# A decoder layer on one core: where the weight-block sums for the MLP are copied and added

**Profile.** The page is one execution under the profiler, slowest core; times in us unless marked ns, Lnnn a source line. Parts: engine busy times, 40 slices in busy tenths (PEclk is TensorE's granted clock), DMA queues, the critical chain, the costliest instruction groups (busy, mean ns, idle before and its releaser), DMA issues. The chain is left out here.

```text
span 678.8 us, 14055 instructions
## 1 busy us (share of the span) xinstructions
PE 667.7 (98%) x5515; PEld 642.8 (95%) x5515; DVE 406.4 (60%) x778; ACT 328.7 (48%) x666; POOL 304.7 (45%) x374
## 2 busy tenths in 40 slices
PE   8999999999999999999989999999999999999996
PEld 5999999999998689999989999999999999999995
DVE  7756656486663645769885653745545537455346
ACT  6766666777655424546363523425325234253122
POOL 4556244454364224325793533534434334243317
PEclk9999999999999999999989999999999999999999
DMA  6457553564739924422739976848755335242003
GB/s 228 153 182 233 147 156 90 129 169 135 202 101 357 352 72 147 153 63 96 203 91 310 248 202 186 230 144 210 226 165 167 105 125 157 92 155 64 1 1 132
DMA packets 57431, 108.28 MB, mean 160 GB/s; under 512 B 6164, under 2 KB 21556, under 8 KB 56598
## 3 DMA queue, kind: packets, MB, share of 16 engines
q1 hardware_dynamic: 46022, 90.90, 39.9%
q0 software_dynamic: 4480, 12.59, 10.9%
q10 hardware_dynamic: 6864, 3.90, 1.9%
HBM read 101.76 MB, written 30.77 MB: 195 GB/s over the span
## 5 line engine op out<-in xcount | busy, mean ns | idle before, releaser
L806 POOL TENSOR_TENSOR w_lo<-w_raw,w_hi 128x256 fp32r<-128x256 f32 x144 | 123.0, 894 | 146.7 <-ACT w_hi L935 146.6
L2014 PE MATMUL acc<-h_hi,w_hi 128*128 128x288 f32 (+1 forms) x416 | 128.8, 310 | 1.1 <-DVE h_lo L1411 0.4
L2014 PE MATMUL acc<-h_lo,w_hi 128*128 128x288 f32 (+1 forms) x416 | 119.6, 288 | 0.0
L2014 PE MATMUL acc<-h_hi,w_lo 128*128 128x288 f32 (+1 forms) x416 | 119.6, 287 | 0.0
L1951 DVE TENSOR_TENSOR res<-res,acc 128x256 f32<-128x256 f32 x96 | 37.7, 434 | 76.0 <-PE acc L2413 76.0
L2014 PEld LDWEIGHTS acc<-h_hi,w_hi 128*128 128x128 f32 x416 | 78.6, 189 | 3.3 <-DVE h_lo L1411 1.8
L2413 PE MATMUL acc<-m_hi,w_lo 128*128 128x256 f32 (+1 forms) x384 | 79.2, 287 | 0.0
L2413 PE MATMUL acc<-m_hi,w_hi 128*128 128x256 f32 (+1 forms) x384 | 79.1, 287 | 0.0
L2413 PE MATMUL acc<-m_lo,w_hi 128*128 128x256 f32 (+1 forms) x384 | 79.1, 287 | 0.0
L2014 PEld LDWEIGHTS acc<-h_lo,w_hi 128*128 128x128 f32 x416 | 78.6, 189 | 0.3
L2014 PEld LDWEIGHTS acc<-h_hi,w_lo 128*128 128x128 f32 x416 | 78.2, 188 | 0.0
(11 more groups left out here) (425 smaller groups left out, 1928.4 us busy)
## 6 DMA issues: line engine op xcount, KB each, us to landing
w_raw<-weights SPq DMA_DIRECT2D x42, 512.0 KB, 3.5
block_sums<-weights SPq DMA_DIRECT2D x24, 512.0 KB, 5.2
raw_a<-weights SPq DMA_DIRECT2D x28, 256.0 KB, 4.6
block_sums<-weights POOLq DMA_DIRECT2D x12, 512.0 KB, 7.5
block_sums<-block_sums POOLq DMA_DIRECT2D x12, 512.0 KB, 6.6
raw_b<-weights SPq DMA_DIRECT2D x24, 256.0 KB, 4.9
raw_c<-weights SPq DMA_DIRECT2D x22, 256.0 KB, 3.3
w_raw<-weights SPq DMA_DIRECT2D x18, 256.0 KB, 3.2
```

The source lines that it names most:

```text
L806: op = pool.tensor_tensor(w_lo[:, slot, part], w_raw[:, stage, part], w_hi[:, slot, part].bitcast(F32), ALU.subtract)
L2014: mm = pe.matmul(out, w[:, slot, cols(k)], x[:, ks[k], halves(hf)], start=(fresh and k == 0 and pas == 0), stop=last)
```

**Timings so far.**

- median of 3 runs: 678.65 us
- profiled execution, its own time: 680.66 us
- its span in the trace: 678.8 us
- TensorE (PE) busy: 667.7 us, 98%
- VectorE (DVE) busy: 406.4 us, 60%
- ScalarE (ACT) busy: 328.7 us, 48%
- GpSimd (POOL) busy: 304.7 us, 45%
- DMA: 108.28 MB, mean 160 GB/s

**Task.**

```python
z = h @ w_in                        # 1024 -> 2816 columns: q, k, v of A and B, u and v of C
o_a = moba_attention(...)           # 6 heads x 64, ALiBi
o_b = stick_breaking_attention(...) # 6 heads x 64
o_c = chunk_spatial_gating(uc, vc, w_s, b_s)
mixed = jnp.concatenate([o_a, o_b, o_c], axis=-1)
h = layer_norm(DEEPNORM_ALPHA * h + mixed @ w_out, ln1_g, ln1_b)
f = jnp.square(jax.nn.relu(h @ w_ff1)) @ w_ff2
h = layer_norm(DEEPNORM_ALPHA * h + f, ln2_g, ln2_b)
```

**Patch.** All copies move from SyncE's queue to ScalarE's: two ahead of the attention items, then two in every three items. All adds move to the units 5 to 20 of GpSimd's projection work: two behind each odd unit, one behind each even one. The places in the rounds and behind later units go. The order of the sums, their sizes and the waits inside `copy_sum` and `add_sum` stay.

```diff
-        SUM_UNITS = (5, 7, 9, 11, 13, 15, 17, 19, 21, 23, 31, 33, 35, 37)
-        SUM_ITEMS = range(2, 2 + 4 * ROUNDS - len(SUM_UNITS))
...
@block.sync
-            def copy_sum(n):
-                t, j = n // 4, ADD_ORDER[n % 4]
-                if n:
-                    sp.wait_ge(sum_copied, 16 * n)
-                sp.dma_start(block_sums[t, j], sum_start(t, j)).then_inc(sum_copied, 16)
-
             def load_unit(u, slot, count):
-                if u in SUM_UNITS:
-                    copy_sum(SUM_UNITS.index(u))
...
                         load_block(it, x)
-                        if x == 3 and it in SUM_ITEMS:
-                            copy_sum(len(SUM_UNITS) + SUM_ITEMS.index(it))
...
@block.gpsimd
             def add_sum(n):
+                if n >= 4 * ROUNDS:
+                    return
                 t, j = n // 4, ADD_ORDER[n % 4]
                 pool.wait_ge(sum_copied, 16 * (n + 1))
                 if n:
                     pool.wait_ge(sum_added, 16 * n)
                 pool.dma_start(block_sums[t, j], sum_addend(t, j), accum_op=ALU.add, max_dma_last_dim=8192).then_inc(sum_added, 16)
-            def sum_behind(u):
-                if u - 2 in SUM_UNITS:
-                    add_sum(SUM_UNITS.index(u - 2))
+            added = 0
             for u in range(4, IN_UNITS + RING):
                 lo_part(u % RING, u % STAGE, u)
-                sum_behind(u)
+                if 5 <= u < 21:
+                    for _ in range(2 if u % 2 else 1):
+                        add_sum(added)
+                        added += 1
...
-                    if x == 1 and it + 1 in SUM_ITEMS:
-                        add_sum(len(SUM_UNITS) + SUM_ITEMS.index(it + 1))
...
@block.scalar
+            def copy_sum(n):
+                if n >= 4 * ROUNDS:
+                    return
+                t, j = n // 4, ADD_ORDER[n % 4]
+                if n:
+                    act.wait_ge(sum_copied, 16 * n)
+                act.dma_start(block_sums[t, j], sum_start(t, j)).then_inc(sum_copied, 16)
+
             read_half(0)
+            copy_sum(0)
             read_half(1)
             stack_q_hi(0, 0)
             stack_k_hi(0)
+            copy_sum(1)
             hi_unit(RING)
             read_half(2)
             hi_unit(RING + 1)
...
                     keep_turned(n - 2)
+                if n % 3 != 1:
+                    copy_sum(2 + n // 3 * 2 + (n % 3) // 2)
```

More of the change, by code:

```diff
@@ L893, in segment @@
                     lo_part((FF0 + j) % RING, (FF0 + j) % STAGE, c["unit"] + j)
-                    sum_behind(c["unit"] + j)
             def rounds():
```

**Predicted.** TensorE was taken to bound the kernel nearly everywhere. GpSimd about 42 us behind, less 9.5 us of slack, leaves some 32 us on top of 678.6 us: 711 us, range 687 to 748.

**After the run.** Run time went up by 5.3%.

The changed kernel takes 714.46 us (median of 4 runs, 711.59 to 719.0), the kernel before 678.43 us in the same runs: a ratio of 1.053, 95% interval 1.046 to 1.060, so 36 us slower. The profiled execution has a span of 713.3 us against 678.8, 34.5 us more.

A forecast was written before the change was run, and what follows sets the result against it.

The forecast's parts named there:

- No gain in the rounds: MLP rounds, 350 to 640 us: TensorE works 289.58 of 290 us, so taking ten copies and adds away gives nothing back.
- The chain of adds: GpSimd, units 5 to 20: 22 serial adds at 7.45 us end at 206.5 us, about 42 us behind at unit 20.
- The slack and the path to TensorE: Two staging slots absorb about 9.5 us of GpSimd's delay; some 32 us stalls ScalarE's high halves, the softmax, then TensorE.
- ScalarE's copies "just enough": ScalarE in attention: a wait of 4.9 us per earlier copy at every 1.5 items of about 3.2 us just fits.
- Density as an extra: Attention stretch: 14 more copies and 16 more adds, DMA engines already 0.52 busy, lengthen landings; no size given.
- The way to the other side: GpSimd: adds issued back to back land in 5 us, 22 end at 153 us, time stays 678.6 us; same 0.09.

**Why the prediction was right in its number, with luck, and wrong in two of its steps.**

**The main cause.** 24 copies and 24 adds of 512 KB, each of which waits for the landing of the one before it, were put into the instruction orders of ScalarE and GpSimd in the attention stretch, where both engines have work that TensorE needs within a few microseconds. The kernel went from 678.43 to 714.46 us. With three copies and three adds in flight, in the same places but with the sums in another order, it took 688.60 us: 25.9 of the 36 us came back while the DMA engines grew fuller (0.94 against 0.84 between 80 and 190 us). That part was the price of the waits, not of the bytes. With all of it begun three weight units later as well, the kernel took 678.90 us against 679.50 us for the kernel before, at a DMA share of 1.02; so the last 10 us came from the early start, where sums, constants and key pages load at once; whether by waits or by traffic was not separated. A later start with both chains left one at a time was not run.

**No gain in the rounds: right.** The prediction held that TensorE, at 289.58 of 290 us there, would give nothing back for thinner traffic. It worked 289.87 of 290 us after, at a DMA share of 0.39 instead of 0.56.

**The chain of adds: right in its pace.** The prediction put 22 adds at 7.45 us each ahead of the low half of weight unit 20 (GpSimd's share in making that unit ready), at 206.5 us and 42 us behind. The adds came 7.51 us apart, and that low half started at 211.66 us, 44.8 us behind. The make-up differs: an add landed in 6.88 us on average instead of 7.45, and 0.63 us lay between a landing and the next issue, which the sum had left out. Two errors of about the same size cancelled. With the copies three in flight and the adds still one at a time the adds stood 7.54 us apart and the kernel took 709.98 us, so this chain is enough for 31 us with almost no waits for copies (4.5 us) beside it.

**The slack and the path to TensorE: a step that failed.** The two staging slots were to swallow 9.5 us of GpSimd's delay (a sum with some 3 us in it that no row shows), and the rest was to reach ScalarE as late weights. 44.8 - 9.5 = 35.3 us looks like the 36.0 us measured, but that is chance. With the adds alone moved, which is what this sum is about, GpSimd was 43.9 us behind and the kernel only 27.9 us slower: 16.0 us were swallowed. With the copies three in flight it was 44.5 us behind and the kernel 31.3 us slower, which makes 13.2. With the adds alone ScalarE stood 39.9 us in front of weights. In the changed kernel it stood for weights only 4.2 us and for copies 40.2 us; when the copies were put three in flight, its waits for weights rose to 36.2 us. The path that was predicted exists, but in the changed kernel the waits for copies stood in front of it.

**ScalarE's copies "just enough": the other step that failed.** The prediction set a copy of 4.9 us against 1.5 attention items of about 3.2 us and added nothing to its sum for the chain of copies. Landings rose to 6.0 us and ScalarE stood 40.2 us in front of copies. Longer landings are not what made it costly: with only the copies moved they landed in 4.7 us, sooner than assumed, and the kernel still took 696.82 us, 18.2 us more. A comparison of averages does not show it; one reading, argued from the timeline and not tested, is that the items are no even row, and that one long copy (7.70 us at 49.56 us) moves all that stands behind it, here the query stacks by 6.4 us. With the adds three in flight and the copies left one at a time the kernel took 718.88 us, no faster than the changed one. So there are two chains, each enough to slow the kernel, and their costs overlap: 18.2 and 27.9 us alone, 36 us together.

**Why 711 us was near all the same.** The sum had some 32 us for the adds, where the adds alone cost 27.9 us, and nothing for the copies, which brought another 7.9 us on top (706.56 to 714.46). One term too large and one left out make 711 against 714.46 us: the number owes something to luck.

**Density as an extra: wrong in its direction for the adds.** The prediction let all landings lengthen with the traffic. Those of copies and weights did (4.9 to 6.0 and 3.6 to 4.9 us), those of the adds did not (7.43 to 6.88 us on average). The page "Trainium Kernel Development and Optimization" of the Trainium skill, under Key Constraints, says that DMAs from SyncE, ScalarE and GpSimd run on the same 16 engines and interleave, and that issuing from several saves only the sequencer's time to issue. The runs agree as far as they go: with the adds moved in both, the copies landed in 6.0 us from ScalarE's queue and in 5.6 us from SyncE's.

**The way to the other side did not come.** That way was that adds issued back to back land in 5 us, so that the pace holds and the time stays 678.6 us. They landed in 6.88 us on average and came 7.51 us apart. Nor would it have been enough: with the copies left one at a time and GpSimd's waits for sums down from 95.5 to 25.7 us, the kernel took 718.88 us.

**Not in the prediction: the clock.** TensorE's granted clock was 1.00 between 80 and 190 us before and 0.91 after, a mean of the levels 1.2 and 2.4 GHz, as its work there fell from 110.00 to 90.49 us of 110. The 10.0 us of longer busy time over the same matmuls fit that, but no run takes the clock's share apart from the waits'. With the copies three in flight the clock was 0.97 there, and the kernel was 4.5 us faster. In the two kernels with both copies and adds in flight, where TensorE was busy 107.77 and 108.46 us of those 110, it was 1.00.

**What to carry to other kernels.**

Background DMAs that must each wait for the last one's landing form a chain, and whichever engine carries the waits is held to that chain's pace: compare landing plus issue gap, times the number ahead of a deadline, with the pace of the engine's own work, and do it for every engine that carries one. Where the two come out about equal, count it as a cost: the copies that were "just enough" on average cost 18.2 us by themselves. Where two such chains run side by side, loosening one shows almost nothing (4.5 us, and nothing, here) and loosening both shows the cost (25.9 us). Before moving such traffic away to spare bandwidth, let several go in flight and keep them out of the first loads; between 80 and 190 us a DMA share near 1 did no harm while hardly anybody waited.

**What the runs showed that was not expected.**

An add landed sooner where the adds went one at a time (6.6 and 5.8 us) than with three in flight and the start three units later (9.8 and 8.3 us), yet the slower landings gave the faster kernel: 24 adds came 7.51 us apart in the first and (200.03 - 62.51) / 23 = 5.98 us apart in the second. The landing time of one DMA says little of what the traffic costs.

The kernel with the fullest DMA engines (1.02 busy, 275 GB/s between 80 and 190 us) was the fastest of the six tried, and the one with three adds in flight and the copies one at a time, at 0.80 and 210 GB/s, the slowest (718.88 us).
